# The final norm and the turn of the output inside the last down projection

**Profiler page.** The page is one execution under the profiler, slowest core; times in us unless marked ns, Lnnn a source line. Parts: engine busy times, 40 slices in busy tenths (PEclk is TensorE's granted clock), DMA queues, the critical chain, the costliest instruction groups (busy, mean ns, idle before and its releaser), DMA issues.

```text
span 2116.5 us, 32200 instructions
## 1 busy us (share of the span) xinstructions
PE 2068.6 (98%) x11856; PEld 1798.3 (85%) x11856; DVE 1072.8 (51%) x1788; ACT 840.4 (40%) x1310; POOL 189.6 (9%) x176
## 2 busy tenths in 40 slices
PE   6999999999999999999999999999999999999997
PEld 5999999999888988888888888888888888888886
DVE  4224777655662656545754433444435654434443
ACT  4534444543231554445643222334436643312322
POOL 1004000110110010101000000110105001100100
PEclk8999999999999999999999999999999999999998
DMA  3333111133333233332023333333332033333331
GB/s 113 89 93 90 41 42 50 41 90 89 99 104 110 81 91 99 107 100 60 1 60 100 91 104 89 93 104 96 91 88 65 1 97 91 104 95 89 92 104 63
DMA packets 321774, 174.96 MB, mean 83 GB/s; under 512 B 6544, under 2 KB 318992, under 8 KB 321696
## 3 DMA queue, kind: packets, MB, share of 16 engines
q1 hardware_dynamic: 321696, 173.92, 28.2%
HBM read 171.80 MB, written 2.10 MB: 82 GB/s over the span
## 4 chain that ended last, share of the span: by engine, by line
PE 67%; DVE 1%; ACT 1%; issue 0%; DMA 0%; POOL 0%; ACTq 0%; DVEq 0%; POOLq 0%; SPq 0%
PE ps L1753 38%; PE ps L1759 19%; PE ps L2187 3%; PE ps L2163 3%; PE ps L2143 2%; PE ps L2172 2%; PE ps L2221 0%; PE ps L2234 0%; ACT w_hi L673 0%; PE ps L1844 0%; DVE w_lo L1107 0%; DMA raw<-w_in_a 0%; PE ps L1834 0%; PE ps L2113 0%; DVE ls L1646 0%
## 5 line engine op out<-in xcount | busy, mean ns | idle before, releaser
L1753 PE MATMUL ps<-z_hi,w_hi 128*128 128x512 f32 (+2 forms) x2128 | 644.4, 343 | 4.3 <-DVE z_lo L1200 2.4
L1107 DVE TENSOR_TENSOR w_lo<-raw,w_hi 128x1024 fp32r<-128x1024 f32 (+2 forms) x298 | 383.8, 1289 | 519.9 <-ACT w_hi L673 518.6
L1753 PE MATMUL ps<-z_lo,w_hi 128*128 128x512 f32 (+2 forms) x2128 | 635.3, 339 | 0.0
L673 ACT ACTIVATE w_hi<-raw 128x1024 fp32r<-128x1024 f32 (+2 forms) x298 | 328.4, 1102 | 469.3 <-PE ps L1759 422.6
L1759 PE MATMUL ps<-z_hi,w_lo 128*128 128x512 f32 (+2 forms) x2128 | 444.5, 339 | 0.0
L1753 PEld LDWEIGHTS ps<-z_hi,w_hi 128*128 128x128 f32 x2128 | 367.2, 189 | 56.2 <-issue 6.3
L1753 PEld LDWEIGHTS ps<-z_lo,w_hi 128*128 128x128 f32 x2128 | 366.1, 189 | 44.6
L1759 PEld LDWEIGHTS ps<-z_hi,w_lo 128*128 128x128 f32 x2128 | 345.0, 189 | 45.1
L1753 PE MATMUL ps<-g_hi,w_hi 128*128 128x512 f32 x528 | 207.7, 393 | 0.5 <-POOL g_lo L611 0.5
L1753 PE MATMUL ps<-g_lo,w_hi 128*128 128x512 f32 x528 | 207.7, 393 | 0.0
L611 POOL TENSOR_TENSOR g_lo<-gv,g_hi 128x512 f32 x66 | 85.7, 1299 | 1082.5 <-ACT g_hi L956 1082.5
(11 more groups left out here) (287 smaller groups left out, 2323.0 us busy)
## 6 DMA issues: line engine op xcount, KB each, us to landing
raw<-w_gate_up SPq DMA_DIRECT2D x88, 512.0 KB, 3.7
raw<-w_down SPq DMA_DIRECT2D x48, 704.0 KB, 4.3
raw<-w_in SPq DMA_DIRECT2D x44, 512.0 KB, 3.7
raw<-w_up SPq DMA_DIRECT2D x44, 512.0 KB, 3.7
raw<-w_out SPq DMA_DIRECT2D x24, 512.0 KB, 3.6
raw<-w_in_b SPq DMA_DIRECT2D x14, 512.0 KB, 3.7
raw<-w_in_a SPq DMA_DIRECT2D x12, 512.0 KB, 3.7
raw<-w_branch SPq DMA_DIRECT2D x8, 512.0 KB, 3.6
```

The lines of the kernel that those rows point to most:

```text
L673: act.activation(w_hi[s][:, 0:width], raw[s][:, 0:width], ACT.Copy).then_inc(hi_done, 1)
L1107: dve.tensor_tensor(w_lo[s][:, 0:width], raw[s][:, 0:width], w_hi[s][:, 0:width].bitcast(F32), ALU.subtract).then_inc(lo_done, 1)
L1753: pe.matmul(out, w_hi[s][:, w0 + k * P:w0 + (k + 1) * P], rhs[:, lo:lo + width], start=a, stop=False)
```

**Timings so far.**

- Median of 3 runs: 2121.04 us (2118.85 to 2122.18)
- The profiled execution: 2118.7 us, its span 2116.5 us
- TensorE busy: 2068.6 us, 98% of the span
- VectorE, ScalarE, GpSimd busy: 51%, 40%, 9%
- Mean granted TensorE clock: 0.992
- End of the last product of the last unit: 2094.88 us
- End of the last copy out of PSUM: 2111.65 us

**Computes.**

```python
def rmsnorm_2(x, g):
    x32 = x.astype(jnp.float32)
    y = x32 * lax.rsqrt(jnp.mean(x32 * x32, axis=-1, keepdims=True) + EPS)
    return (y * g.astype(jnp.float32)).astype(x.dtype)
...
        h = rmsnorm_2(x, norm_ffn[i])
        gu = h @ w_gate_up[i]
        x = x + (jax.nn.silu(gu[..., :D_FF_2]) * gu[..., D_FF_2:]) @ w_down[i]
    return rmsnorm_2(x, norm_final)
```

**Patch.** In the last down projection each unit's tile of H, once its residual is added, is multiplied by the weight vector (ScalarE; VectorE for the last tile) into a tile of its own, turned by TensorE in the middle of the next unit's products, and copied to `out_rows` without the factor. The last unit runs as two halves of 256 tokens, in two banks of PSUM. Its sum of squares is taken over `acc` (units 0 to 6) and the square of the last tile in two matmuls per 128 tokens, so that the last square isn't added to `acc`. The sums then stand with tokens on partitions, as the rows of the output do, and the factor is applied to the rows: VectorE and GpSimd scale columns 0 to 895 in place, ScalarE scales columns 896 to 1023 while it copies them. The factor is not spread over partitions. The loop over the units is written out for this projection. `out_rows` moves to SBUF that the feed-forward part doesn't use.

```diff
...
+
+        HALF_SEQ, DONE = SEQ // 2, (KD - 1) * P
+
+        def last_bank(m, half=0):
+
+            i, b = (2, 1) if half else (2 + m % 4 // 2, m % 2)
+            return ps[i][:, b, :]
+
+        def last_z(m):
+
+            return (ur, vr)[m % 2]
+
+        def last_scale(c):
+
+            return stat[:, 5, c:c + 1]
...
-                sp.wait_ge(out_copied, c + 1)
+                sp.wait_ge(last[("out_dve", "out_pool")[c % 2]], c // 2 + 1)
+                sp.wait_ge(last["out_act"], c + 1)
...
+            pool.wait_ge(last["rows"], KD - 1)
+            for half in range(2):
+                c = 2 * half + 1
+                pool.wait_ge(last["inv"], 6 * half + 6)
+                pool.tensor_scalar(out_rows[:, c, 0:DONE], out_rows[:, c, 0:DONE], last_scale(c), 1.0,
+                                   ALU.mult, ALU.mult).then_inc(last["out_pool"], 1)
...
+            def last_squares():
+
+                n, freed = UNITS["down1_b"], FREED["down1_b"]
+
+                def rows(m):
+                    act.wait_ge(last["turned"], m + 1)
+                    act.activation(out_rows[:, :, m * P:(m + 1) * P],
+                                   last_bank(m).rearrange("p (c f) -> p c f", c=CHUNKS), ACT.Copy)\
+                       .then_inc(last["rows"], 1)
+                act.preload_act_table_set("sqrt_and_others")
+                for m in range(KD - 1):
+                    s = m % 2
+                    act.wait_ge(ps_free[s], freed[s] + 2 + m // 2)
+                    if m >= 2:
+                        act.wait_ge(last["acc"], m)
+                    act.activation(sq[s][:, 0:SEQ], H[:, m, META:], ACT.Square).then_inc(last["sq"], 1)
+                    if m >= 2:
+                        act.wait_ge(last["turned"], m - 1)
+                    act.activation(last_z(m)[:, 0:SEQ], H[:, m, META:], ACT.Identity, scale=vec("out_g", m))\
+                       .then_inc(last["z"], 1)
+                    if m < 6:
+                        split_hi(n + m + 2, s, SLOT)
+                    if m:
+                        rows(m - 1)
+                rows(KD - 2)
+                for half in range(2):
+                    lo = half * HALF_SEQ
+                    act.wait_ge(last["add"], half + 1)
+                    act.activation(sq[1][:, lo:lo + HALF_SEQ], H[:, KD - 1, META + lo:META + lo + HALF_SEQ],
+                                   ACT.Square).then_inc(last["sq"], 1)
+                    act.wait_ge(last["inv"], 6 * half + 1)
+                    act.activation(stat[:, 1, 2 * half:2 * half + 2], stat[:, 0, 2 * half:2 * half + 2], ACT.Sqrt)\
+                       .then_inc(last["root"], 1)
+                    act.wait_ge(last["turned"], KD + half)
+                    act.wait_ge(last["inv"], 6 * half + 6)
+                    for i in range(2):
+                        c = 2 * half + i
+                        act.activation(out_rows[:, c, DONE:], last_bank(KD - 1, half)[:, i * P:(i + 1) * P],
+                                       ACT.Identity, scale=last_scale(c)).then_inc(last["out_act"], 1)
...
-                    ffn("1", SEQ, ffn2[1], norm_o, norm_f1)
+                    ffn("1", SEQ, ffn2[1], None, norm_f1)
             layer(0)
             layer(1)
-            norm_act(norm_o, SEQ)
-
-            act.wait_ge(out_turned, 1)
-            for c in range(CHUNKS - 1):
-                act.activation(out_rows[:, c, 0:D // 2], ps[c][:, 0, :], ACT.Copy)
-            act.wait_ge(out_turned, 2)
-            for c in range(CHUNKS):
-                if c == 3:
-                    act.activation(out_rows[:, c, 0:D // 2], ps[c][:, 0, :], ACT.Copy)
-                act.activation(out_rows[:, c, D // 2:], ps[c][:, 1, :], ACT.Copy).then_inc(out_copied, 1)
...
+            def last_residual():
+
+                n = UNITS["down1_b"]
+                dve.memset(acc[:, 0:SEQ], 0.0).then_inc(last["acc"], 1)
+                for m in range(KD - 1):
+                    s = m % 2
+                    dve.wait_ge(used, n + m + 3)
+                    dve.tensor_tensor(H[:, m, META:], H[:, m, META:], psv(SEQ, s), ALU.add).then_inc(ps_free[s], 1)
+                    dve.wait_ge(last["sq"], m + 1)
+                    dve.wait_ge(last["acc"], m + 1)
+                    dve.tensor_tensor(acc[:, 0:SEQ], acc[:, 0:SEQ], sq[s][:, 0:SEQ], ALU.add).then_inc(last["acc"], 1)
+                    if m < 6:
+                        split_lo(n + m + 2, s, SLOT)
+                for half in range(2):
+                    c, lo = 2 * half, half * HALF_SEQ
+                    tile = H[:, KD - 1, META + lo:META + lo + HALF_SEQ]
+                    dve.wait_ge(used, n + KD + 2 + half)
+                    dve.tensor_tensor(tile, tile, ps[1][:, half, 0:HALF_SEQ], ALU.add).then_inc(last["add"], 1)
+                    dve.wait_ge(last["add"], half + 1)
+                    dve.wait_ge(last["turned"], KD - 2)
+                    dve.tensor_scalar(last_z(KD - 1)[:, lo:lo + HALF_SEQ], tile, vec("out_g", KD - 1), 1.0,
+                                      ALU.mult, ALU.mult).then_inc(last["z"], 1)
+                    v, root, y, yy, f, better = (stat[:, i, c:c + 2] for i in range(6))
+                    done = 6 * half
+                    dve.wait_ge(last["sum"], half + 1)
+                    dve.tensor_scalar(v, ps[0][:, 1, c:c + 2], 1.0 / D, EPS, ALU.mult, ALU.add).then_inc(last["inv"], 1)
+                    dve.wait_ge(last["root"], half + 1)
+                    dve.reciprocal(y, root).then_inc(last["inv"], 1)
+                    dve.wait_ge(last["inv"], done + 2)
+                    dve.tensor_tensor(yy, y, y, ALU.mult).then_inc(last["inv"], 1)
+                    dve.wait_ge(last["inv"], done + 3)
+                    dve.tensor_tensor(f, yy, v, ALU.mult).then_inc(last["inv"], 1)
+                    dve.wait_ge(last["inv"], done + 4)
+                    dve.tensor_scalar(f, f, -0.5, 1.5, ALU.mult, ALU.add).then_inc(last["inv"], 1)
+                    dve.wait_ge(last["inv"], done + 5)
+                    dve.tensor_tensor(better, y, f, ALU.mult).then_inc(last["inv"], 1)
+                    dve.wait_ge(last["inv"], done + 6)
+                    dve.wait_ge(last["rows"], KD - 1)
+                    dve.tensor_scalar(out_rows[:, c, 0:DONE], out_rows[:, c, 0:DONE], last_scale(c), 1.0,
+                                      ALU.mult, ALU.mult).then_inc(last["out_dve"], 1)
...
-            norm_inverse(norm_o, SEQ)
-            for k in range(KD):
-                dve.scalar_tensor_tensor(h_tile(SEQ, k), h_tile(SEQ, k), vec("out_g", k), psv(SEQ, 3),
-                                         ALU.mult, ALU.mult).then_inc(norm_o["z"], 1)
...
-                    gemm(f"down{tag}_{half}", tokens, 4, g_hi, g_lo, FH,
-                         lambda k: pe.wait_ge(*s.at("lo", 2 + b * FH + k)))
+                    if b and tag == "1":
+                        last_gemm(lambda k: pe.wait_ge(*s.at("lo", 2 + FH + k)))
+                    else:
+                        gemm(f"down{tag}_{half}", tokens, 4, g_hi, g_lo, FH,
+                             lambda k: pe.wait_ge(*s.at("lo", 2 + b * FH + k)))
+
+            def last_gemm(tile_ready):
+
+                n, freed = UNITS["down1_b"], FREED["down1_b"]
+
+                def turn(m, half=0, chunks=CHUNKS):
+                    pe.wait_ge(last["z"], m + 1 + half)
+                    if m >= 4:
+                        pe.wait_ge(last["rows"], m - 3)
+                    for i in range(chunks):
+                        lo = half * HALF_SEQ + i * P
+                        x = pe.transpose(last_bank(m, half)[:, i * P:(i + 1) * P], last_z(m)[:, lo:lo + P], ident)
+                    x.then_inc(last["turned"], 1)
+
+                def sums(half):
+
+                    pe.wait_ge(last["acc"], KD)
+                    pe.wait_ge(last["sq"], KD + half)
+                    for c in range(2 * half, 2 * half + 2):
+                        for x, a in ((acc, True), (sq[1], False)):
+                            y = pe.matmul(ps[0][:, 1, c:c + 1], x[:, c * P:(c + 1) * P], ones[:, 0:1],
+                                          start=a, stop=not a)
+                    y.then_inc(last["sum"], 1)
+
+                for m in range(KD - 1):
+                    s = m % 2
+                    outs = [(ps[s][:, 0, :], 0, SEQ)]
+                    pe.wait_ge(ps_free[s], freed[s] + 1 + m // 2)
+                    if m == 0:
+                        pe.wait_ge(lo_done, n + 3)
+                        for k in range(FH):
+                            tile_ready(k)
+                            x = products(0, k, 0, g_hi[:, k, :], g_lo[:, k, :], outs, k == 0, k == FH - 1)
+                    else:
+                        pe.wait_ge(hi_done, n + m + 1)
+                        for k in range(FH):
+                            rounded(s, k, 0, g_hi[:, k, :], g_lo[:, k, :], outs, k == 0)
+                            if k == 5:
+                                turn(m - 1)
```

(58 more changed lines are left out.)

**Estimate beforehand.** TensorE bounds this end: the last product 7.2 us later at 2102.1, factor 2106.0, scaling 2107.1, store 4.85 end the span at 2112.0, 4.5 earlier, perhaps 0.5 more; forecast 2116.0 us, range 2112.5 to 2119.5.

**Outcome.** Change in run time: -0.37%.

The kernel after took 2113.11 us (median of 7 runs, 2109.97 to 2114.32) against 2120.13 us for the kernel before (7 runs, 2118.85 to 2122.18). The medians are 7.0 us apart. The ratio, taken over all the runs and not from the two medians, is 0.9963, 95% interval 0.9952 to 0.9975: faster by about 7.8 us, with an interval of 5 to 10.

A forecast was written before the change was run, and what follows sets the result against it.

The forecast's parts named there:

- The bound: Last down projection: TensorE's products run back to back until 2094.88 us, then a 21.6 us tail of steps each waiting.
- The price of a transpose: Product stream of the last down projection: thirty transposes moved ahead of the last product, 0.19 us each, cost 5.7 us.
- the last unit in halves: End of the product stream: 66 matmuls of 256 columns at 0.125 us take 8.25 us, 0.63 more than whole.
- The early sums: Product stream, last unit: the first half's sums, four matmuls, cost TensorE 0.84 us.
- from the last product to the factor: Tail: 5.19 us falls to 3.95, without the accumulator addition (0.7) and with half-width residual and square (0.5).
- GpSimd's pass: Tail, behind the factor: GpSimd scales 896 columns in 1.1 us, going by 0.62 us for 512.
- the store: End of the span: the old 4.85 us, perhaps 0.5 less because two late stores carry less than four.
- The other side: Product stream: each transpose insertion stalls about 1.2 us in eight units, taking back 9.6 us, giving 2125.5; slower 0.05.

**Why the direction was right and the size wrong.**

**Main cause.** The kernel is faster because its transposes no longer wait for the factor, and because the factor is no longer spread and multiplied in ahead of them. Before, the tail (all that comes behind the last product) was one line: last product, square, sums, factor, spread, weighting, 32 transposes, copies, store, 21.6 us in all. With the weight vector applied early and the factor to the rows, the transposes are done before the factor exists, and spread and weighting pass are gone from the tail. That alone, with all transposes behind the last product and the last unit whole, took 66.50 us from the first residual addition of the last down projection to the end of the span, against 74.84 in the kernel before: 8.3 us of the 8.5 that the change gave there (66.32 us). The same variant timed 2112.02 us against 2120.77. No run takes the steps of this rearrangement apart; on the chain before, spread and first weighting pass took 2.9 us and the transposes 6.1. The other two parts of the change cancel. Putting the transposes between products costs 2.46 us (68.96 against 66.50 with the last unit whole), since there TensorE sets the pace. The last unit in halves gives 2.64 us (66.32 against 68.96), as its first rows can be stored early: with the halves kept and all stores held until the last rows were scaled, the stretch took 68.99 us.

**The bound.** The forecast said that TensorE's products run back to back up to the last one and that a chain of waits follows. That was right. In the kernel after, from the first addition to the last product, TensorE is busy for 57.75 of 57.76 us, at granted clock 1.00 (busy us and count of PE, PEld, DVE, ACT and POOL, then the clock, DMA share, GB/s):

```profile
2046.21:2103.97 57.76, 57.75 (x302) 48.61 (x300) 21.85 (x29) 21.07 (x31) 1.16 (x1) 1.00 0.17 51
```

**The price of a transpose: the step that failed.** The forecast moved thirty transposes into the stream at 0.19 us each, read off the tail of the kernel before (32 in 6.09 us), and got 5.7 us. It took a price read in one stage for a price in another. In that tail TensorE had half its clock: 0.50 of the full clock from 2097.5 to 2107.7 us, after the engine had stood idle from 2094.88 to 2097.1 us and had begun the short sums at 2097.12. The granted clock there (columns as above), and the weight loads of TensorE in the kernel before from 2106.5 us on:

```profile
2097.50:2107.70 10.20, 7.86 (x36) 6.85 (x37) 6.35 (x14) 1.83 (x5) 0.00 (x0) 0.50 0.00 0
...
2106.32 1.08 PEld L2234 LDWEIGHTS ps<-con,H 128*128 128x128 f32 x5
```

Five transposes took 1.08 us at half clock, 0.22 each; the last eleven, at 1.00, took 1.16 us, 0.105 each. In the stream the clock is 1.00 and a unit's four take 0.44 us. With each of the 28 transposes of tiles 0 to 6 done twice the stretch grew by 3.01 us, 0.107 each. So thirty cost 3.4 us, waits of 0.14 us for the seventh tile included, not 5.7. The 1.16 us of those last eleven stood in the trace before; splitting the stretch by granted clock would have shown them.

The Trainium skill, "TensorE: Matmul & The Clock Gate", section "What's actually happening", says that "the default state is throttled, and activity releases the throttle", with states of 1.2 and 2.4 GHz. The trace agrees: 0.50 in the sparse tail, 1.00 in the stream, and with 15 extra products in the idle places of the old tail 1.00 there too, where the spread fell from 2.09 to 1.17 us. The half clock from 911.6 to 915.0 us, amid dense products, doesn't fit it, and its cause is open.

**But the slow clock was a small part of the old tail.** With 15 extra products in its idle places and the clock at 1.00, the transposes of the kernel before still took 5.7 us instead of 6.09, since VectorE's weighting passes came every 0.66 us. Sums, spread and transposes together got 2.0 us shorter, and the stretch 1.2 us, as the extra products held the sums up by 0.7. The rearrangement was worth 8.3.

**The other terms of the stream.** For the last unit in halves the forecast took 66 products at 0.125 us, 8.25 us; they took 7.88 (0.119 each). The early sums, forecast at 0.84 us, took 0.80. In all the last product came 4.5 us later and not 7.2. This is 2.7 us of the 3.5 us by which the forecast (5.0 us less) missed the stretch (8.5 us less).

**The tail.** The forecast had 3.95 us from the last product to the factor, and 5.4 us from there to the end (GpSimd's pass 1.1, the store 4.85 less 0.5). Its own terms give 3.99 us for the first (5.19 less 0.7 and 0.5), a slip too small to matter. Measured were 3.49 and 5.07 us. The second half's sums ran at full clock, 1.06 us from their start to the first use of the result, where those of the kernel before took 1.46. GpSimd's pass was shown as 1.4 to 1.5 us, longer than forecast. Two late stores instead of four gained more than the forecast's 0.5 us: from the last rows written to the end of the span it was 3.47 us (2109.06 to 2112.53), 1.4 less than 4.85. Holding all four back until the last rows were scaled cost 2.67 us, which at some 400 GB/s is the time of 1.05 MB. The old 4.85 us were not the price of four stores in full, as their transfers had begun 1.1 us ahead of the last copy's end (2110.5 against 2111.65 us). The Trainium skill, "DMA: Bandwidth & Descriptors", section "Where 436 GB/s comes from", gives 435 GB/s as the ceiling of the SBUF ports and about 358 GB/s as what binds a core between HBM and SBUF. The trace agrees with the first only: the late stores moved 382 to 437 GB/s in most slices of 0.15 us, and 1.05 MB in about 2.6 us.

**The other side.** The forecast's strongest way to a slower kernel was that each insertion would stall the stream by 1.2 us, through a late weighted tile or a late weight split. It didn't happen: six units are 8.03 to 8.08 us long, the products around the transposes keep their 0.231 us each, and only the seventh tile's four took 0.14 us more (0.58 instead of 0.44).

**The time.** Forecast were 2116.0 us from 2121.04; measured were 2113.11 us against 2120.13 (ratio 0.9963, interval 0.9952 to 0.9975). The time lies within the forecast's range of 2112.5 to 2119.5 us, near its lower end. Of the 2.9 us by which it is below the forecast, 0.9 are that the kernel before itself came out at 2120.13 us. The stretch gives 8.5 us, the ratio 7.8 us; the 0.7 us between them lie inside the interval.

**Left open.** Two stretches of 3.4 us at half clock, far ahead of the change, stood in the profile after and not in the one before. Every variant of the kernel after had such stretches in its profiled execution, the kernel before had none, with or without the extra products. Timed runs of the kernel before had mean granted clocks from 0.990 to 0.993 and spans from 2115.6 to 2121.1 us, so its executions differ as well. Whether the change makes them likelier wasn't settled.

**What to carry to other kernels.**

Ask what the last long piece of work really needs. A factor per row commutes with a transpose, so the transposes can go ahead of the factor. This was worth 8.3 us with all of them behind the last product, and 5.9 (68.96 against 74.84 us) with most of them between products. Work moved from an idle stretch of the bounding engine into its busy stream is not hidden: here it gave 2.5 us back. Price it in the stage into which it moves, at that stage's granted clock, and find out first whether the stage that it leaves was paced by that engine at all. Starting half of a store early was worth the time of its bytes, 2.7 us for 1.05 MB.

**What the runs showed that had not been expected.**

- A float32 transpose of 128x128 took 0.107 us at granted clock 1.00 and 0.22 us at 0.50. The Trainium skill, "TensorE: Matmul & The Clock Gate", section "Part 4: PE-mode transpose", puts a transpose in a kernel at about 275 ns and says that full clock does not engage for that mode. The trace before differs on the clock: it went from 0.50 to 1.00 at 2107.8 us, when TensorE had done nothing but transposes since 2102.99 us. The measurement decides. On the time the two may agree: one record of a transpose in the kernel after lasts 0.272 us (the median of 32), while the starts lie some 0.11 us apart, as the records overlap.
- Fifteen products of 512 columns placed in the idle stretches were enough to hold the clock at 1.00 through the old tail. They were worth 1.2 us of the stretch in the profiled execution, and nothing that the timed runs could show (2120.43 against 2120.07 us).
- VectorE scaled 128x896 float32 values in 0.69 us, GpSimd in 1.4 to 1.5 us; the same split of rows between them leaves GpSimd last.
